# Decode state updates in four row bands: four sequences per round, four banks, parts of 1 MB

### What does this kernel compute?

```python
def gla_chunk(s, inp):
    q, k, v, gk = inp
    b = jnp.cumsum(gk, axis=2)
    ...
    o = jnp.einsum('nhts,nhsv->nhtv', a, v) + jnp.einsum('nhtd,nhdv->nhtv', q * jnp.exp(b), s)
    b_last = b[:, :, -1:, :]
    s_new = jnp.exp(b_last[:, :, 0, :])[..., None] * s + jnp.einsum('nhsd,nhsv->nhdv', k * jnp.exp(b_last - b), v)
    return s_new, o
```

### What was edited?

The eight sequences become four pairs. Keys and values of a pair (three parts of 8 rows) lie in one of four bands that begin at rows 0, 32, 64 and 96; the rest of a band is zero. In a round `u = (e, d)` the member `e` of each pair is updated for half `d` of the state's rows: four matmuls over 24 rows each, one per band, into `gbank[0]` to `gbank[3]`. The keys of the other member are zeroed in ScalarE's copy out of PSUM (`kms`, with a scale of 0 or 1 per row), and GpSimd selects nothing. `S0` holds two parts, one per `d`, each of four sequences and 1 MB. Reads sum over four sequences at a time, and VectorE adds up four such results in `o2_read`. The rounds lie in the groups j = 4, 5 and 6; `stage` moves to the buffers of the later phases.

```diff
+PAIRS = NSEQ // 2
+PAIR = 2 * DSEQ
+PROW = 3 * PAIR
+READ_AT = {(4, 1): 0, (5, 1): 1, (6, 1): 2, (6, 4): 3}
+UPDATE_AT = {(4, 5): 0, (5, 3): 1, (6, 3): 2, (6, 5): 3}
+READ_SEEN = {(4, SLOTS + 1): 0, (5, SLOTS + 1): 1, (6, SLOTS + 1): 2, (6, UNITS): 3}
+UPDATE_SEEN = {(4, UNITS + 1): 0, (5, SLOTS + 3): 1, (6, SLOTS + 3): 2, (6, UNITS + 1): 3}
+STORED_AT = {(4, 2): 0, (5, 1): 1, (6, 1): 2, (6, 2): 3}
...
+            def seq_read(h, u):
+                e, d = divmod(u, DT)
+                pe.wait_ge(qk_pool, 5 * h + 4)
+                pe.wait_ge(g_free[3], g_available(h, 3, f"r{u}"))
+                pe.wait_ge(s0_landed[d], 16 * (2 * h + e + 1))
+                for q in range(PAIRS):
                     for n in range(NB):
-                        nc.tensor.matmul(gbank[3][DEC * n:DEC * (n + 1), 0:P], q_seq[:, d, i, :],
-                                         S0[:, s, d, n * P:(n + 1) * P], start=(i == 0 and d == 0),
-                                         stop=(i == NSEQ - 1 and d == DT - 1))
+                        last = nc.tensor.matmul(gbank[3][DEC * n:DEC * (n + 1), 0:P], q_seq[:, d, 2 * q + e, :],
+                                                S0[:, d, q, n * P:(n + 1) * P], start=(q == 0), stop=(q == PAIRS - 1))
+                last.then_inc(g_full[3], 1)
+            def seq_update(h, u):
+                e, d = divmod(u, DT)
+                for q in range(PAIRS):
+                    pe.wait_ge(g_free[q], g_available(h, q, f"d{u}"))
+                for q in range(PAIRS):
+                    band = slice(BLOCK * q, BLOCK * q + PROW)
+                    nc.tensor.matmul(gbank[q][:, :], kms[band, e, d, :], vstk[band, :], start=True, stop=True)\
+                        .then_inc(g_full[q], 1)
...
-            def seq_write(h, i):
-                pe.wait_ge(kms_ready, NSEQ * h + i + 1)
-                state_update(h, f"d{i}", kms[:, i % 2, :, :], vstk[:, :])
...
+                        if j == 4 and i == SLOTS + 2:
+                            act.wait_ge(g_full[3], g_filled(h, 3, "kst"))
+                            act.wait_ge(masks_ready, 1)
+                            for e in range(2):
+                                last = nc.scalar.activation(kms[:, e, :, :], gbank[3][:, 0:DK], ACT.Copy,
+                                                            scale=segmask[:, e:e + 1])
...
+            def seq_state(h, u):
+                e, d = divmod(u, DT)
...
+                for q in range(PAIRS):
+                    i = 2 * q + e
+                    dve.wait_ge(g_full[q], g_filled(h, q, f"d{u}"))
+                    nc.vector.scalar_tensor_tensor(out=S0[:, d, q, :], in0=S0[:, d, q, :], scalar=ebl[:, d, 3 + i:4 + i],
+                                                   in1=gbank[q][:, :], op0=ALU.mult, op1=ALU.add).then_inc(g_free[q], 1)
...
+            def load_state(h, u):
+                e, d = divmod(u, DT)
+                pool.wait_ge(s0_stored[d], 16 * (2 * h + e) + 1)
+                pool.dma_start(S0[:, d, :, :], state_gla[0, e:NSEQ:2, h, d * P:(d + 1) * P, :]
+                               .rearrange("q p v -> p q v")).then_inc(s0_landed[d], 16)
...
-            def select_keys(h, i):
-                if i >= 2:
-                    pool.wait_ge(g_full[2], g_filled(h, 2, f"d{i - 2}"))
-                    alone(pool)
-                nc.gpsimd.tensor_scalar(kms[:, i % 2, :, :], kstk[:, :, :], segmask[0:96, i:i + 1], None, ALU.mult)\
-                    .then_inc(kms_ready, 1)
```

More of the change, by code:

```diff
@@ L86 @@
 WA_W = WA_LO + RANK
-S0_SLOTS = 3
 WARM_FIRST, WARM_SUM, WARM_NEXT = 9, 6, 16
-PIECE_SEQS = {5: [0, 1, 2], 6: [3, 4, 5], 7: [6, 7]}
-READ_AFTER = [SLOTS - 1, SLOTS, SLOTS + 2]
-UPDATE_AFTER = [SLOTS + 3, UNITS, UNITS + 2]
+PAIRS = NSEQ // 2
+PAIR = 2 * DSEQ
+PROW = 3 * PAIR
+PARTS = 2 * DT
+READ_AT = {(4, 1): 0, (5, 1): 1, (6, 1): 2, (6, 4): 3}
[3 more added lines that the diff above has]
+STORED_AT = {(4, 2): 0, (5, 1): 1, (6, 1): 2, (6, 2): 3}
 O2_W = DEC + META
@@ L124, in build @@
         minus_half = sb("minus_half", [P, NTT])
-        stage = sb("stage", [P, NB, N])
         consts = ExitStack()
@@ L130, in build @@
         block_mask = sb("block_mask", [P, 4, BLOCK], BF16)
-        segmask = sb("segmask", [P, NSEQ])
+        segmask = sb("segmask", [P, 2 * P // PAIR])
         carry = sb("carry", [P, T], BF16)
@@ L163, in head_buffers @@
                 bT=sb("bT", [P, DT, T]), qh=sb("qh", [P, DT, CHUNK]), prod=sb("prod", [P, 4, CHUNK]),
-                ktok=sb("ktok", [P, 2, DT, P]), kst=sb("kst", [P, DT, 96], F32R), vst=sb("vst", [P, NB, 96], F32R),
+                ktok=sb("ktok", [P, 2, DT, P]), kst=sb("kst", [P, DT, P], F32R), vst=sb("vst", [P, NB, P], F32R),
                 V=sb("V", [P, NB, T]), F=sb("F", [P, NB, N]), kt2=sb("kt2", [BAND + META, P]),
-                kstk=sb("kstk", [96, DT, P]), kms=sb("kms", [96, 2, DT, P], F32R), tmpA=sb("tmpA", [P, CHUNK]),
+                kms=sb("kms", [P, 2, DT, P], F32R), tmpA=sb("tmpA", [P, CHUNK]),
                 onT=sb("onT", [P, NB, N]), QK=sb("QK", [P, NB, T]), A=sb("A", [P, NB, T]), B=sb("B", [P, NB, T]),
-                vtok=sb("vtok", [P, 3, DV]), vstk=sb("vstk", [96, DV], F32R), att=sb("att", [P, 3, CHUNK]),
-                S=sb("S", [P, DT, DV]), S0=sb("S0", [P, S0_SLOTS, DT, DV]), uD=sb("uD", [P, NB, NSEQ, 6]),
+                vtok=sb("vtok", [P, 3, DV]), vstk=sb("vstk", [P, DV], F32R), att=sb("att", [P, 3, CHUNK]),
+                S=sb("S", [P, DT, DV]), S0=sb("S0", [P, DT, PAIRS, DV]), o2_read=sb("o2_read", [P, P]), uD=sb("uD", [P, NB, NSEQ, 6]),
                 tails=sb("tails", [P, NB, 18]), ebl=sb("ebl", [P, DT, 11]),
@@ L174, in build @@
         lev, eb, kh, bT, qh, prod, ktok, kst, vst = (hb[k] for k in "lev eb kh bT qh prod ktok kst vst".split())
-        V, Fs, kt2, kstk, kms, tmpA, onT, QK = (hb[k] for k in "V F kt2 kstk kms tmpA onT QK".split())
-        A, B, vtok, vstk, att, S, S0, uD = (hb[k] for k in "A B vtok vstk att S S0 uD".split())
+        V, Fs, kt2, kms, tmpA, onT, QK = (hb[k] for k in "V F kt2 kms tmpA onT QK".split())
+        A, B, vtok, vstk, att, S, S0, uD, o2_read = (hb[k] for k in "A B vtok vstk att S S0 uD o2_read".split())
         tails, ebl, ss, rs, ms = (hb[k] for k in "tails ebl ss rs ms".split())
@@ L181, in tail_buffers @@
         def tail_buffers():
-            return (sb("f_hi", [P, KT, N], F32R), sb("f_lo", [P, KT, N], F32R),
+            return (sb("f_hi", [P, KT, N], F32R), sb("f_lo", [P, KT, N], F32R), sb("stage", [P, NB, N]),
                     sb("pair", [P, 2, NB, N]), sb("diag", [P, 2, NTT, TT]), sb("yrow", [P, NTT, D]),
@@ L188, in build @@
         consts.close()
-        f_hi, f_lo, pair, diag, yrow, ln_w_row, ln_rows, nb_parts, nb_cols, wb_cols = phase(tail_buffers)
+        f_hi, f_lo, stage, pair, diag, yrow, ln_w_row, ln_rows, nb_parts, nb_cols, wb_cols = phase(tail_buffers)
         x_hi_flat, x_lo_flat = (x[:, :, :].rearrange("p k t -> p (k t)") for x in (x_hi, x_lo))
@@ L251, in build @@
         vst_ready = sem("vst_ready")
-        kms_ready = sem("kms_ready")
         tails_ready = sem("tails_ready")
@@ L265, in build @@
         sc1_ready = sem("sc1_ready")
-        s0_landed = [sem(f"s0_landed{s}") for s in range(S0_SLOTS)]
-        s0_stored = [sem(f"s0_stored{s}") for s in range(S0_SLOTS)]
+        s0_landed = [sem(f"s0_landed{s}") for s in range(DT)]
+        s0_stored = [sem(f"s0_stored{s}") for s in range(DT)]
         S_final = sem("S_final")
@@ L516, in _ @@
             sp.wait_ge(out_stored, 16 * (D // GW) * (NTT + 1))
-            for s in range(S0_SLOTS):
-                sp.wait_ge(s0_stored[s], 1 + 16 * HEADS * len(range(s, NSEQ, S0_SLOTS)))
+            for d in range(DT):
+                sp.wait_ge(s0_stored[d], 1 + 16 * HEADS * 2)
             sp.wait_ge(S_stored, 1 + 16 * HEADS)
@@ L652, in state_update @@
                         .then_inc(g_full[1 + d], 1)
[L654 to L662, removed]
-                    for n in range(NB):
-                        nc.tensor.matmul(gbank[3][DEC * n:DEC * (n + 1), 0:P], q_seq[:, d, i, :],
-                                         S0[:, s, d, n * P:(n + 1) * P], start=(i == 0 and d == 0),
-                                         stop=(i == NSEQ - 1 and d == DT - 1))
+            def seq_read(h, u):
[4 more added lines that the diff above has]
+                for q in range(PAIRS):
+                    for n in range(NB):
+                        last = nc.tensor.matmul(gbank[3][DEC * n:DEC * (n + 1), 0:P], q_seq[:, d, 2 * q + e, :],
[9 more added lines that the diff above has]
+                        .then_inc(g_full[q], 1)
             def rows_to_features(h, k, use, src, rows):
@@ L682, in last_chunk @@
                 half = DV // 2
+                pe.wait_ge(g_free[3], g_available(h, 3, "o2"))
+                alone(pe)
                 def out(q):
@@ L696, in sequences @@
             def sequences(h, j):
-                if j not in PIECE_SEQS:
+                if j < 4:
```

(128 more changed lines are left out.)

### What does the profiler show before the change?

One profiled execution on the slowest core, in us unless ns is written; L12 is line 12 of the kernel. 1 busy time (PEld: TensorE's weight loads), 2 busy tenths in 40 slices (PEclk: granted clock), 3 DMA queues, 4 the chain that ended last, 5 costly groups with the idle time before them and its releaser, 6 DMA issues.

```text
span 1912.6 us, 35463 instructions
## 1 busy us (share of the span) xinstructions
PE 1890.7 (99%) x15168; PEld 1848.0 (97%) x15168; DVE 1043.2 (55%) x1208; ACT 799.8 (42%) x1075; POOL 317.5 (17%) x407
## 2 busy tenths in 40 slices
PE   8999999999999999999999999999999999999997
PEld 7999999999999999999999999999999999999996
DVE  5656545565555644565466775444544454445555
ACT  5643445434454345543353453333333333333331
POOL 3430203212032120321100121001100010001400
PEclk9999999999999999999999999999999999999998
DMA  6655765457655576546654555555555555555542
GB/s 189 199 154 144 245 215 158 145 151 247 210 158 152 159 239 211 155 144 185 212 181 156 164 168 166 166 166 164 170 167 166 168 166 167 166 165 166 167 157 80
DMA packets 176501, 330.33 MB, mean 173 GB/s; under 512 B 11108, under 2 KB 30032, under 8 KB 176248
## 3 DMA queue, kind: packets, MB, share of 16 engines
q1 hardware_dynamic: 160936, 290.82, 50.3%
q10 hardware_dynamic: 10208, 19.55, 2.9%
q0 software_dynamic: 5200, 17.69, 2.8%
HBM read 306.59 MB, written 21.38 MB: 171 GB/s over the span
## 4 chain that ended last, share of the span: by engine, by line
PE 91%; issue 5%; DVE 2%; POOL 1%; DMA 0%; ACT 0%; POOLq 0%; DVEq 0%; ACTq 0%
PE bank L383 28%; PE bank L385 28%; PE bank L384 28%; PE gbank L651 2%; PE gbank L443 1%; PE gbank L664 1%; PE bank L409 1%; DMA x_small<-in_meta 0%; DVE yrow L1725 0%; PE gbank L528 0%; PE gbank L635 0%; DVE w_lo L363 0%; POOL x_hi L1990 0%; PE gbank L803 0%; PE bank L415 0%
## 5 line engine op out<-in xcount | busy, mean ns | idle before, releaser
L363 DVE TENSOR_TENSOR w_lo<-raw,w_hi 128x1024 fp32r<-128x1024 f32 x544 | 708.1, 1304 | 804.7 <-ACT w_hi L358 803.9
L358 ACT ACTIVATE w_hi<-raw 128x1024 fp32r<-128x1024 f32 x544 | 574.2, 1058 | 917.6 <-PE bank L385 915.0
L383 PE MATMUL bank<-x_hi,w_hi 128*128 128x288 f32 (+2 forms) x3008 | 894.9, 297 | 0.7 <-DVE w_lo L363 0.7
L384 PE MATMUL bank<-x_lo,w_hi 128*128 128x288 f32 (+2 forms) x3008 | 890.9, 296 | 0.0
L385 PE MATMUL bank<-x_hi,w_lo 128*128 128x288 f32 (+2 forms) x3008 | 888.6, 295 | 0.0
L383 PEld LDWEIGHTS bank<-x_hi,w_hi 128*128 128x128 f32 x3008 | 565.3, 188 | 10.8 <-issue 8.2
L384 PEld LDWEIGHTS bank<-x_lo,w_hi 128*128 128x128 f32 x3008 | 565.3, 188 | 3.2 <-issue 1.9
L385 PEld LDWEIGHTS bank<-x_hi,w_lo 128*128 128x128 f32 x3008 | 564.7, 188 | 0.0
L383 PE MATMUL bank<-f_hi,w_hi 128*128 128x288 f32 x1280 | 378.9, 296 | 0.6 <-issue 0.6
L385 PE MATMUL bank<-f_hi,w_lo 128*128 128x288 f32 x1280 | 379.4, 296 | 0.0
L384 PE MATMUL bank<-f_lo,w_hi 128*128 128x288 f32 x1280 | 373.3, 292 | 0.0
(11 more groups left out here) (275 smaller groups left out, 1036.1 us busy)
## 6 DMA issues: line engine op xcount, KB each, us to landing
raw<-in_w SPq DMA_DIRECT2D x256, 512.0 KB, 3.7
raw<-in_w_in SPq DMA_DIRECT2D x224, 512.0 KB, 3.7
out<-S ACTq DMA_DIRECT2D x36, 512.0 KB, 5.1
raw<-in_w_in SPq DMA_DIRECT2D x64, 256.0 KB, 3.1
S<-in_state_gla POOLq DMA_DIRECT2D x32, 512.0 KB, 6.7
raw<-in_w_o SPq DMA_DIRECT2D x32, 512.0 KB, 3.8
xrow<-in_x_prompt SPq DMA_DIRECT2D x4, 512.0 KB, 8.7
out<-yrow SPq DMA_DIRECT2D x8, 192.0 KB, 2.4
```

What stands on the lines that cost most here:

```text
L358: nc.scalar.activation(w_hi[:, s, :, :], raw[:, s, :, :], ACT.Copy).then_inc(hi_ready, 1)
L363: nc.vector.tensor_tensor(w_lo[:, s, :, :], raw[:, s, :, :], w_hi[:, s, :, :].bitcast(F32), ALU.subtract).then_inc(lo_ready, 1)
L383: nc.tensor.matmul(out, wh, a_hi[:, kt, c0:c1], start=(kt == 0), stop=False)
L384: nc.tensor.matmul(out, wh, a_lo[:, kt, c0:c1], start=False, stop=False)
```

### What were the times without the change?

| what | value |
|---|---|
| time, median of 3 runs | 1914.22 us (1913.95 to 1914.87) |
| the profiled execution: its own time, its span | 1914.36 us, 1912.6 us |
| TensorE (PE) busy | 1890.7 us, 99% |
| VectorE (DVE), ScalarE (ACT), GpSimd (POOL) busy | 1043.2, 799.8, 317.5 us |
| chain that ended last | PE 91%, issue 5%, DVE 2%, POOL 1% |
| `select_keys` (L1831) on GpSimd | 29.5 us, 32 times |
| HBM read, written | 306.59 MB, 21.38 MB |

### Did it help?

The edit hardly moved the run time (+0.15%).

The kernel became slower: 1917.09 us, the median of 20 runs (1916.22 to 1917.69), against 1914.19 us for the kernel before (20 runs, 1912.93 to 1915.35). The ratio is 1.0015, with a 95% interval of 1.0008 to 1.0021. The profiled execution spans 1915.3 us. TensorE's clock is not the difference: the mean granted clock is 0.996 of full speed, 0.995 before.

A forecast was written before the change was run, and what follows sets the result against it. The prediction took TensorE's stream to bound the kernel: 9.1 us saved by bands, less 0.5 us for added breaks, gave -8.6 us. It expected 1905.5 us, range 1902 to 1912.5 us.

The forecast's parts named there:

- TensorE sets the end: Whole kernel: TensorE busy 99% of the span, chain of waits 91% TensorE; key selection removed from GpSimd lies off the path.
- A round ties up four banks: VectorE's updates: 0.74 us each, so a round holds its banks about 3 us, near one dense unit.
- the strongest way to a slower time: Bands save little and late parts or full banks hold TensorE some 3 us per head: about 1920 us; slower 0.09.
- Late parts of 1 MB: State transfers: storing and loading 1 MB may take 20 us of some 25 us between two uses of a part.
- Bands save 9.1 us: Decode updates on TensorE: four in bands go out together, 0.57 us per round instead of 1.14 us, over 16 rounds.
- One more break per head costs 0.5 us in all: Dense stream on TensorE: one more break per head, some 0.1 us each by estimate; reads keep number and shape.

### Why was the prediction wrong?

The kernel became 2.9 us slower (1917.09 against 1914.19 us), where 1905.5 us were forecast. The main cause is a new wait of TensorE, 1.4 us in each of the four heads, for one PSUM bank that VectorE emptied too late. With VectorE emptying the fourth bank first, and nothing else changed, the kernel took 1911.29 us: so this wait cost 5.8 us, twice the whole loss. Without it the change is a small gain, 0.9985 of the time before, with an interval of 0.9976 to 0.9994.

**TensorE sets the end: right.** It was busy for 99% of the span before and after, and the 34 us taken off GpSimd bought nothing by themselves.

**"A round ties up four banks": seen, but put on the other side only.** The prediction said that a round holds its banks for about 3 us, near one unit of the dense stream. It named full banks, together with late parts, as the strongest way to a slower time, some 3 us per head, and put nothing for them into its sum. VectorE's four updates took 2.72 us, as forecast. What failed is that no bank was followed to its next user. The fourth read of a head writes the fourth bank one unit after the third round of updates, and VectorE, which goes from the first bank to the fourth, let go of that bank last, at 220.74 us. The read was due at about 219.4 us and started at 220.84 us. Emptying had begun only at 218.02 us, 1.9 us after TensorE had filled the banks, because a weight unit's low part stood ahead of it in VectorE's program. So the forecast held a term of 0 us that measured 5.8 us.

**Late parts of 1 MB: did not happen.** The prediction feared some 20 us for the store and load of a part. A load took 7.3 us and a store 5.1 us at the median. In the first head the part that the waiting read used had landed some 12 us before the read was due.

**Bands save 9.1 us: the mechanism right, the size wrong.** With the same rounds at full height the kernel took 4.3 us longer than with bands, so bands save about half of the forecast. The step took 0.57 us as the price of a pair of updates, from a pair that directly follows a read, and so charged updates with the way out of the read; a bare pair costs 0.47 us. And it priced the round by adding bands to one update, 0.57 us, where a round costs 0.64 us, of which some 0.2 us are the change into the bands and out of them. By the traces 64 updates cost 15.0 us before (64 x 0.235) and 10.2 us after (16 x 0.64): 4.8 us saved.

The Trainium skill, "TensorE: Matmul & The Clock Gate", Part 3 on packing small matmuls, gives a speedup of 3.07 for four tiles of 32 rows at 512 columns. Here four bands of 24 rows took 0.44 us from their start to the next dense matmul against 0.92 us at full height, a factor of 2.1, and 0.64 against 0.93 us with the changes of shape counted, a factor of 1.45; the measurement decides.

**One more break per head costs 0.5 us in all: too low.** Reads and updates break the dense stream 32 times before and after, but 12 of these breaks held reads before, three per head and each shared with an update, and 16 hold reads now, four per head and none shared. With three of four reads cut in halves, 12 more breaks, the kernel took 3.5 us longer, 0.29 us per break, so four more cost about 1.2 us, and 1.3 us at the 0.33 us that the rows give, not the 0.5 us of the estimate.

The sum by the traces: -4.8 us (updates), +1.3 us (four breaks at 0.33 us), +5.6 us (the wait, 4 x 1.4 us), together +2.1 us; measured was +2.9 us. The remaining 0.8 us is not placed; the sum lies within the interval of the ratio (1.5 to 4.0 us).

### What carries over to other kernels?

Where one engine fills several buffers in a round and another empties them, follow each buffer to its next user: empty first the one that is needed first. That costs nothing, and it was worth 5.8 us here, more than the packing that the change was made for. And price a small piece of work inside a dense stream from the last dense instruction before it to the second one behind it, at a place where it stands alone; a row's busy time leaves out the change of shape, and a neighbour's way out gets counted with it.

### What did the hardware show that was not expected?

A change of TensorE between matmuls that fill the whole array and matmuls on bands of it shows in the stream. The first of four 24-row updates starts 0.22 us behind the last dense matmul instead of 0.13 us, and the second dense one behind them starts 0.24 us behind the first. With the same updates over all 128 rows, and nothing else of the round changed, both distances were 0.13 us. So a round in bands pays about 0.2 us beside its matmuls.

Reads that are 32 columns wide show the same 0.22 and 0.24 us, but the way out is not shown to come from their shape. They are float32 matmuls, the band updates fp32r, and behind float32 work the stream is held up even where it fills the array. These are two transposes after the change, and two updates of another state in the kernel before:

```profile
152.44 0.30 PE L388 MATMUL bank<-x_hi,w_lo 128*128 128x288 f32 x1
152.58 0.38 PE L446 MATMUL gbank<-ident,kst 128*128 128x128 f32 x2
152.71 0.38 PE L386 MATMUL bank<-x_hi,w_hi 128*128 128x288 f32 x1
152.94 0.29 PE L387 MATMUL bank<-x_lo,w_hi 128*128 128x288 f32 x1
```

```profile
198.93 1.88 PE L651 MATMUL gbank<-vtok,ktok 128*128 128x512 f32 x4
200.24 0.70 PE L383 MATMUL bank<-x_hi,w_hi 128*128 128x288 f32 x1
200.78 0.30 PE L384 MATMUL bank<-x_lo,w_hi 128*128 128x288 f32 x1
```

The transposes start 0.14 us behind the dense matmul, without a pause, yet the second dense one behind them comes 0.23 us after the first; behind the updates it is 0.54 us.

The Trainium skill, "TensorEngine Tiling (Array Packing)", Key Properties, says that "Changing tiling mode (not just tile) drains the TensorE". The rows of the bands agree with that, with about 0.1 us on each side.
